# Attention heads 0 to 5: projection units in quarters, maxima and combinations in pairs, weight splits first on ScalarE

### Which function is being tuned?

```python
qkv = x @ wqkv                                   # 1024 -> 3 x 1024
q = rope(q.reshape(B, S, 8, 2, 64)); k = rope(k.reshape(B, S, 8, 2, 64))
v = v.reshape(B, S, 8, 128)
s = einsum('bqhmd,bkhmd->bhmqk', q, k) * 64 ** -0.5   # causal, in blocks of 128 queries
p = softmax(s)
a = p[:, :, 0] - lam_full * p[:, :, 1]           # two maps a head, one subtracted
o = rms_norm(einsum('bhqk,bkhe->bqhe', a, v), subln_g) * (1.0 - lambda_init)
return o.reshape(B, S, 1024) @ wo
```

### What does the change do?

The lists of three engines for steps 0 to 5 are put in another order. On TensorE the two projection units of a step are cut into quarters of two row blocks each instead of halves, and other work stands between the quarters; heads 6 and 7 call two quarters where they called a half. On VectorE the maxima and the combinations go in pairs and both ropes stand at the end. On ScalarE the two weight splits stand first in the step. No operation is added or left out.

```diff
@@ -637,20 +637,17 @@
                     nc.scalar.activation(dst, ps[:, o_bank(j), :], ACT.Copy, scale=gain[:, i // 3:i // 3 + 1]).then_inc(oT_done, 1)
 
                 def step(j, it=None):
-                    k_next, q_next, prev = j + 1 < HEADS, j + 2 < HEADS, j > 0
-                    if prev:
+                    for r in (3, 4):
+                        split_w(u0 + 2 * j + r + LEAD, it)
+                    if j:
                         square(j - 1, it)
                     exps(j, 0, it)
-                    if k_next:
-                        split_w(u0 + 2 * j + 3 + LEAD, it)
                     exps(j, 1, it)
-                    if prev:
+                    turned(j, 0, it)
+                    if j:
                         out_head(j - 1, it)
-                    turned(j, 0, it)
+                    turned(j, 1, it)
                     exps(j, 2, it)
-                    if q_next:
-                        split_w(u0 + 2 * j + 4 + LEAD, it)
-                    turned(j, 1, it)
                     exps(j, 3, it)
                     turned(j, 2, it)
                     turned(j, 3, it)
@@ -937,30 +934,23 @@
                     nc.vector.tensor_tensor(qkT[:, par, s, :], qkT[:, par, s, :], mix_scratch[:, s, :], ALU.add).then_inc(roped, 1)
 
                 def step(j, it=None):
-                    k_next, q_next, prev = j + 1 < HEADS, j + 2 < HEADS, j > 0
+                    if j:
+                        mean_square(j - 1, it)
                     head_max(j, 0, it)
-                    if prev:
-                        mean_square(j - 1, it)
+                    head_max(j, 1, it)
+                    if j:
+                        norm_head(j - 1, it)
                     combine(j, 0, it)
-                    if prev:
-                        norm_head(j - 1, it)
-                    head_max(j, 1, it)
-                    if k_next:
-                        split_w(u0 + 2 * j + 3 + LEAD, it)
                     combine(j, 1, it)
-                    if k_next:
-                        rope_first(2 * j + 3, it)
+                    split_w(u0 + 2 * j + 3 + LEAD, it)
                     head_max(j, 2, it)
+                    head_max(j, 3, it)
+                    split_w(u0 + 2 * j + 4 + LEAD, it)
                     combine(j, 2, it)
-                    if k_next:
-                        rope_second(2 * j + 3, it)
-                    if q_next:
-                        split_w(u0 + 2 * j + 4 + LEAD, it)
-                    head_max(j, 3, it)
                     combine(j, 3, it)
-                    if q_next:
-                        rope_first(2 * j + 4, it)
-                        rope_second(2 * j + 4, it)
+                    for r in (3, 4):
+                        rope_first(2 * j + r, it)
+                        rope_second(2 * j + r, it)
 
                 for r in range(3):
                     split_w(u0 + r + LEAD)
@@ -1152,13 +1142,13 @@
 
         def up_unit(u, bank, it=None, part=None):
 
-            if part != 1:
+            if not part:
                 split_ready(u, it)
-            ks = range(KD) if part is None else range(part * KD // 2, (part + 1) * KD // 2)
+            ks = range(KD) if part is None else range(part * KD // 4, (part + 1) * KD // 4)
             for k in ks:
                 w = [x[:, k * P:(k + 1) * P] for x in (weight_hi(u), weight_lo(u))]
                 m = exact(ps[:, bank, :], w, (xT_hi[:, k, :], xT_lo[:, k, :]), k == 0, k == KD - 1)
-            if part != 0:
+            if part in (None, 3):
                 m.then_inc(w_used, 1)
 
         def up_columns(u, bank, at):
@@ -1345,7 +1335,7 @@
                     return base if it is None else it * (2 * n) + base
 
                 def unit(r, it=None, part=None):
-                    if r >= 2 and part != 1:
+                    if r >= 2 and not part:
                         pe.wait_ge(rope_taken, at(it, 2, 2 * H0 + r - 1))
                     up_unit(u0 + r, r % 2, it, part)
 
@@ -1396,28 +1386,28 @@
                     e.then_inc(o_turned, 1)
 
                 def step(j, it=None):
-                    k_next, q_next, prev = j + 1 < HEADS, j + 2 < HEADS, j > 0
+                    key, query = 2 * j + 3, 2 * j + 4
                     scores(j, 0, it)
-                    if k_next:
-                        unit(2 * j + 3, it, 0)
+                    unit(key, it, 0)
                     scores(j, 1, it)
-                    if k_next:
-                        unit(2 * j + 3, it, 1)
-                    if prev:
+                    unit(key, it, 1)
+                    unit(key, it, 2)
+                    if j:
                         turn_head(j - 1, it)
                     turn_diff(j, 0, it)
                     scores(j, 2, it)
+                    turn_diff(j, 1, it)
+                    scores(j, 3, it)
+                    unit(key, it, 3)
+                    unit(query, it, 0)
                     values(j, 0, it)
-                    if q_next:
-                        unit(2 * j + 4, it, 0)
-                    turn_diff(j, 1, it)
                     values(j, 1, it)
-                    scores(j, 3, it)
-                    if q_next:
-                        unit(2 * j + 4, it, 1)
+                    unit(query, it, 1)
                     turn_diff(j, 2, it)
+                    unit(query, it, 2)
+                    turn_diff(j, 3, it)
+                    unit(query, it, 3)
                     values(j, 2, it)
-                    turn_diff(j, 3, it)
                     values(j, 3, it)
 
                 unit(0)
@@ -1442,11 +1432,13 @@
                 scores(y, 0, None)
                 scores(y, 1, None)
                 unit(2 * z + 1, None, 0)
+                unit(2 * z + 1, None, 1)
                 turn_diff(y, 0, None)
                 scores(y, 2, None)
                 turn_diff(y, 1, None)
                 scores(y, 3, None)
-                unit(2 * z + 1, None, 1)
+                unit(2 * z + 1, None, 2)
+                unit(2 * z + 1, None, 3)
                 turn_head(y - 1, None)
                 values(y, 0, None)
                 turn_diff(y, 2, None)
```

### What did one profiled run look like?

The page is one execution under the profiler, slowest core; times in us unless marked ns, Lnnn a source line. Parts: engine busy times, 40 slices in busy tenths (PEclk is TensorE's granted clock), DMA queues, the critical chain, the costliest instruction groups (busy, mean ns, idle before and its releaser), DMA issues.

```text
span 2277.3 us, 29411 instructions
## 1 busy us (share of the span) xinstructions
PE 2202.0 (97%) x10792; PEld 1822.1 (80%) x10792; DVE 1063.9 (47%) x1498; ACT 714.9 (31%) x1208; POOL 82.1 (4%) x98
## 2 busy tenths in 40 slices
PE   8998999999998989999999999999999999999998
PEld 7766888887887978888788888878886678888787
DVE  3677622323489966222334523233537766222334
ACT  3345322223333423222223322222324453222222
POOL 0000000000030003000000000000000000000000
PEclk9999999999999999999999999999999999999999
DMA  5210243333332015333231333333231114333331
GB/s 203 63 49 30 86 135 92 92 100 103 101 103 93 1 42 154 92 97 104 94 97 55 107 92 92 103 100 92 77 118 55 48 42 118 100 92 92 101 102 56
DMA packets 256534, 203.40 MB, mean 89 GB/s; under 512 B 6240, under 2 KB 235744, under 8 KB 256464
## 3 DMA queue, kind: packets, MB, share of 16 engines
q1 hardware_dynamic: 252832, 189.42, 27.7%
q0 software_dynamic: 3632, 13.02, 1.8%
HBM read 200.32 MB, written 2.10 MB: 89 GB/s over the span
## 4 chain that ended last, share of the span: by engine, by line
PE 93%; ACT 2%; DVE 2%; issue 1%; DMA 0%; POOL 0%; POOLq 0%; ACTq 0%; SPq 0%; DVEq 0%
PE ps L1144 28%; PE ps L1146 27%; PE ps L1145 27%; PE ps L1515 3%; PE ps L1388 2%; PE ps L1365 2%; PE ps L1215 1%; ACT diffT L624 1%; PE ps L1377 1%; PE ps L1368 1%; DVE x_nat L824 1%; PE ps L1582 0%; ACT xT_hi L487 0%; PE ps L1226 0%; PE ps L1395 0%
## 5 line engine op out<-in xcount | busy, mean ns | idle before, releaser
L1144 PE MATMUL ps<-xT_hi,w_hi 128*128 128x512 f32 (+1 forms) x1784 | 689.4, 386 | 4.4 <-issue 3.7
L1146 PE MATMUL ps<-xT_hi,w_lo 128*128 128x512 f32 (+1 forms) x1784 | 684.6, 384 | 0.0
L1145 PE MATMUL ps<-xT_lo,w_hi 128*128 128x512 f32 (+1 forms) x1784 | 684.1, 383 | 0.0
L763 DVE TENSOR_TENSOR w_lo<-raw,w_hi 128x1024 fp32r<-128x1024 f32 x340 | 418.3, 1254 | 337.3 <-ACT w_hi L474 336.8
L474 ACT ACTIVATE w_hi<-raw 128x1024 fp32r<-128x1024 f32 x340 | 357.6, 1057 | 665.4 <-PE ps L1146 663.9
L1144 PEld LDWEIGHTS ps<-xT_hi,w_hi 128*128 128x128 f32 x1784 | 336.6, 189 | 68.8 <-issue 5.6
L1146 PEld LDWEIGHTS ps<-xT_hi,w_lo 128*128 128x128 f32 x1784 | 336.6, 189 | 65.8
L1145 PEld LDWEIGHTS ps<-xT_lo,w_hi 128*128 128x128 f32 x1784 | 336.8, 189 | 63.3
L1129 DVE TENSOR_TENSOR hid<-gate,ps 128x512 f32 (+1 forms) x88 | 60.5, 688 | 672.1 <-PE ps L1146 672.1
L1144 PE MATMUL ps<-w_hi,a_hi 128*128 128x512 f32 x832 | 326.4, 392 | 6.6 <-ACT a_hi L477 6.4
L1146 PE MATMUL ps<-w_hi,a_lo 128*128 128x512 f32 x832 | 324.3, 390 | 0.0
(11 more groups left out here) (123 smaller groups left out, 1773.3 us busy)
## 6 DMA issues: line engine op xcount, KB each, us to landing
raw<-in_w SPq DMA_DIRECT2D x264, 512.0 KB, 4.0
raw<-in_wqkv SPq DMA_DIRECT2D x48, 512.0 KB, 3.8
raw<-in_pw SPq DMA_DIRECT2D x24, 512.0 KB, 4.4
raw<-in_wo SPq DMA_DIRECT2D x16, 512.0 KB, 3.5
ln_gb<-in_g POOLq DMA_DIRECT2D x8, 512.0 KB, 4.1
ln_gb<-in_b POOLq DMA_DIRECT2D x8, 512.0 KB, 5.8
x_nat<-in_x SPq DMA_DIRECT2D x4, 512.0 KB, 5.3
out<-x_nat SPq DMA_DIRECT2D x4, 512.0 KB, 2.6
```

Of the source, the lines that this page charges most:

```text
L763: nc.vector.tensor_tensor(weight_lo(u), raw[:, r, :], weight_hi(u).bitcast(f32), ALU.subtract).then_inc(w_lo_done, 1)
L1144: nc.tensor.matmul(dst, lhs[0], rhs[0], start=start, stop=False, skip_group_check=check)
L1145: nc.tensor.matmul(dst, lhs[0], rhs[1], start=False, stop=False, skip_group_check=check)
L1146: return nc.tensor.matmul(dst, lhs[1], rhs[0], start=False, stop=stop, skip_group_check=check)
```

### How fast was the old version?

| | before |
|---|---|
| time, median of three runs | 2277.75 us (2276.66 to 2279.14) |
| the profiled execution, time and span | 2279.11 us, 2277.3 us |
| TensorE (PE) busy | 2202.0 us, 97% |
| VectorE (DVE) busy | 1063.9 us, 47% |
| ScalarE (ACT) busy | 714.9 us, 31% |
| GpSimd (POOL) busy | 82.1 us, 4% |
| chain that ended last | PE 93%, ACT 2%, DVE 2%, issue 1% |
| granted TensorE clock, mean | 0.993 |

### Faster or slower?

New time over old: 0.9851, so faster.

The changed kernel takes 2243.76 us, the median of four runs (2243.14 to 2244.43), where the kernel before took 2277.32 us beside it (2276.66 to 2279.14): a ratio of 0.9851, 95% interval 0.9838 to 0.9863, or 33.6 us less.

The account below looks back on a forecast made before the run. TensorE, busy 97% of the span, was taken to bound the kernel. 2277.75 less 20.9 for removed waits plus 2.4 for breaks gave 2259.2, stated as 2260 us, between 2252 and 2272.

Parts of the forecast that it names:

- What bounds the kernel, and which waits go: TensorE, busy 97% of the span, bounds the kernel; all three waits per head in heads 0 to 5 should go.
- 12 x 1.74 = 20.9 us for the removed waits: TensorE, twelve heads: removing waits of 0.47, 0.58 and 0.69 us, 1.74 us a head, saves 20.9 us.
- What the breaks cost: TensorE's projection units, six stretches in place of four: 0.2 us a head for both new breaks and their waits, 2.4 us.
- the query's rope: VectorE: begins about 2.1 us before the head ends, ends some 0.7 us into the next head.
- each difference would still be ready 1 us or more ahead of its turning: VectorE: maxima and differences come later, but each is still ready 1 us or more before its turning.
- The prediction's way to a slower kernel: Maxima held behind ropes and mean square miss each head's first turning: new 2.2 us wait, 26 us, 2285 us; slower 0.07.

### Why was the prediction right in kind and too small?

**The main cause of the 33.6 us: TensorE no longer stands idle between a turned block and its values in heads 0 to 5.** Before, it turned a block, waited for ScalarE's copy out of PSUM and only then multiplied; now other work stands between them. With the three waits of each head put back in TensorE's list and the new orders of VectorE and ScalarE kept, the kernel took 2276.4 us beside 2277.6 for the kernel before (ratio 0.9992, interval 0.9983 to 1.0002). With one of the three put back it took 2255.2, with two 2265.4, against 2243.8 with none: steps of 11.5, 10.1 and 11.0 us, in 12 heads each. Each step is the cost of a wait less about 1.4 us, for with it one break in the projection units falls away.

**What bounds the kernel, and which waits go: right.** The prediction said that TensorE sets the end and that all 36 waits for the copied block vanish. They did: 21.3 us before, no such line after.

**The step that failed: 12 x 1.74 = 20.9 us for the removed waits.** The 1.74 are the three idle times shown in one head, 0.47, 0.58 and 0.69 us. By the starts of its matmuls, a head became 2.90 us shorter (21.75 to 18.85): 2.30 behind the turnings, 0.59 because the values no longer restart after a wait and run in two stretches instead of four, 0.26 because the first block's values stand further from the copies that they need, less 0.26 for more breaks in the projection units. The term should have been about 3.15 us a head, not 1.74. Two things hid most of the rest:

- A shown wait begins at the end of the turning's record, and that end is modelled. The fourth turning's record lasts 0.60 us in both kernels, yet other work starts 0.35 us after its start when there is some to start. The real loss was 1.28 - 0.35 = 0.93 us where 0.69 was shown. The Trainium skill's page "Perfetto Trace Analysis", section "Tensor Engine Instruction (MATMUL, LD_WEIGHTS)", calls TensorE's end time an estimate from the instruction's size. The Trainium skill's page "TensorE: Matmul & The Clock Gate", section "Step-by-step: what each phase is for", says that one matmul's drain overlaps the next one's fill; the trace fits this, with that start 0.25 us ahead of the record's end.
- Work that restarts after a wait is slower. The third block's six matmuls by the values took 0.78 us behind a wait and 0.66 without one. The fourth's eight took 1.09 behind a wait; without one, the 14 of both blocks take 1.65 in a row, which leaves 0.99 for the eight.

The wait of TensorE's weight loads (PEld) for the same copies, in the trace of before, was nearer the truth, and the prediction did not use it:

```profile
PEld ps L1388 <- ACT diffT L624: 29.9, 36, 0.9
```

29.9 us where TensorE's matmuls show 21.3; that line, too, is gone after. With one, two and three of the waits put back it showed 11.1, 20.9 and 29.4 us, where the kernel lost 11.5, 21.6 and 32.6 and the matmuls showed 8.2, 15.2 and 20.9.

**What the breaks cost: about right.** The projection units stand in six stretches a head instead of four, with other matmuls between. Forecast were 0.2 us a head for the two more breaks, measured 0.26.

**VectorE: right in kind, the rope later than forecast.** The forecast was that the query's rope would end about 0.7 us into the next head and that each difference would still be ready 1 us or more ahead of its turning. The rope began 1.45 us before the head's end where 2.1 was forecast, and ended 1.3 us into the next (at 151.65, where the first scores started at 150.31). The differences came in time: the first was ready at 155.42 for a turning at 156.41, which is the smallest margin, 0.99 us, and the second at 156.33 for 157.59. The prediction's way to a slower kernel, a new wait of 2.2 us ahead of the first turning in each head, did not come.

**What the prediction left out: the orders need each other.** The new order of TensorE alone, with VectorE and ScalarE as before, took 2322.0 us; the two new orders with TensorE as before took 2289.6. Other work between a turning and its values gives the gain on TensorE; VectorE's order has to come with it, so that this work's inputs are there in time. ScalarE's new order matters little: with ScalarE's old order alone put back the kernel took 2246.7 us. That VectorE's order is the one that has to come along follows from these two runs together; no run put VectorE's old order back alone.

### What carries over to other kernels?

Where TensorE turns a block, lets another engine copy it and then uses it, put between them a stretch of unrelated matmuls at least as long as the copy and its signals; here a quarter of a projection unit, 1.48 us, covered copies of 0.49 and 0.60 us. Size such a wait by the distance between starts, from the turning's first matmul to that of the next work, less the same distance where unrelated work follows at once, and add the slower restart; the shown idle time was 60% of what came back (1.74 of 2.9 us a head). Where no trace has the second distance yet, the weight loads' wait for the same copies is the nearer figure (29.9 us in the whole program, where 33.6 came back). And when one engine's list is reordered, follow the lists of the engines that feed it: TensorE's new order with the old orders of VectorE and ScalarE made the kernel 2% slower.

### What was not expected of the hardware?

TensorE's busy time fell by 13.5 us (2202.0 to 2188.5) with the same 10792 matmuls: a share of what the profile calls busy was waiting or refilling. A break between a projection unit's matmuls and other matmuls costs about 0.12 us: a stretch of 6 matmuls takes 1.48 us and one of 12 takes 2.84, not 2.96; one of 30, in the run with all three waits put back, takes 6.91, not 5 x 1.48 = 7.40.
